# GLA heads of a hybrid mixer layer: the next head's projections and the previous head's output projection recorded between the steps of a head's scan

## Chip, cores and metric

One Trainium2 chip, eight NeuronCores. Every core runs the same program on its own share of the batch (two prompt sequences of 256 tokens and one sample of 1024 tokens, so 1536 tokens) with all weights; the cores exchange nothing. The metric is the device time of the slowest core in microseconds. Most executions of one kernel agree within a few tenths of a per cent.

## What is computed

One layer of a diffusion backbone: half-step SwiGLU FFN, then a mixer, then a second FFN and a final norm. The mixer adds gated linear attention (GLA, 4 heads) and Mamba-2 heads (SSD), which share one input and one output projection. The change touches GLA alone. Cut from the reference, for one direction:

```python
q, k, v, r, af, ab, z, xbc, dtf, dtb = split(h @ w_in)      # per head: q,k 128, v,r 256 wide
log_a = log_sigmoid(lr @ gla_w_a2[d] + gla_b_a[d]) / 16     # the gate, lr = af or ab
# chunked scan: S_t = diag(a_t) S_{t-1} + k_t^T v_t ; o_t = q_t S_t
q_i, k_i = q * exp(g - g_ref), k * exp(g_ref - g)           # g: cumulative log_a in a chunk
o = tril(q_i k_i^T) v + (q * exp(g)) S_before
S = S * exp(g_last) + (k * exp(g_last - g))^T v
o = rmsnorm(o_forward + o_backward) * silu(r)
x = x + gate * (concat(o, y_ssd) @ w_out)
```

## The kernel before

Activations lie with features on partitions: `xT` (residual, f32) and `hT` (normalised input, bf16) hold all 1536 tokens. The function `mixer_sg` runs twice, first for the small group (the two prompts, 512 tokens, NT = 512), then for the big group (the sample, NT = 1024). Each run does the GLA heads one after the other and then the SSD heads. NCK is the number of chunks of 128 tokens (4 or 8) and NTL the number of tiles of 512 (1 or 2).

For one GLA head the program records, in this order:

- **projections**: `qT` and `kT` (one accumulation of 8 matmuls of 512 columns for each tile, evicted by ScalarE with a scale), `ktok` (four chunks to a bank, evicted by VectorE), and for each chunk one accumulation of 8 matmuls for v and r side by side: VectorE evicts `vtok`, then ScalarE evicts `rs` with Silu. That is 14 accumulations in the big group, 7 in the small one.
- **gate**: small matmuls, then Exp and Ln on ScalarE, and the split into a high part `lh` and a low part `ll` on VectorE; 2·NCK/4 steps.
- **c2**: cumulative sums by matmul, two Exp (`Eqg`, `Ek`), three products on VectorE (`qi`, `ki`, `qg`) and a copy of the decay column (`dec`); NCK steps.
- **kst**: a matmul pair, one Exp, one product; 2·NCK/4 steps.
- **comb**: the masked scores; NCK/4 steps.
- **scan**: for each chunk and direction ScalarE stores the state, TensorE makes the update, VectorE adds it (in the big group 8 steps, in the small one 2 steps for two sequences).
- **g5**: the output. `g5_A` is the matmuls of two chunks; `g5_B` is Square twice, Ln, Exp on ScalarE, the norm and the product with `rs` on VectorE, four transposes on TensorE, and a copy to `oT` on ScalarE; NCK/2 steps. `oT` lies over `qT` and `kT`.
- **outproj**: one load of `w_out`, then 8·NTL accumulations of two matmuls, each added to `xT` by VectorE.

Each engine runs its instructions strictly in the order recorded here. The helper class `Prog` tracks reads and writes by pages of 512 bytes of SBUF and by banks of PSUM and puts semaphore waits ahead of an instruction; two readers of one PSUM bank are ordered too, which is why the Silu of a chunk waits for VectorE's copy of the same bank. `bank()` hands out all eight PSUM banks in turn. Weights come through four slots (`next_slot`, `load_slot`), loaded from GpSimd's queue as soon as a slot is free. All matmuls have line 138 of the profile, transposes 142, activations 159, tensor-tensor operations 162, scalar-tensor-tensor 179, ScalarE copies 184, VectorE copies 186, DMA issues 192. ScalarE's table loads (ACT_TABLE_LOAD) stand in no source line: they are put ahead of an activation whose function isn't in the table loaded last.

Of the kernel before, what the change touches and what calls it, by code (L numbers as in the profile page):

```python
# [6 lines left out]
F32 = mybir.dt.float32  # L7
BF16 = mybir.dt.bfloat16
AF = mybir.ActivationFunctionType
ALU = mybir.AluOpType  # L10
# [278 lines left out]
def build(stage=2, debug=False):  # L289
# [35 lines left out]
    with contextlib.ExitStack() as es:  # L325
# [196 lines left out]
        if stage >= 2:  # L522
# [75 lines left out]
            def mixer_sg(T0, NT, seqs, v, is2d):  # L598
# [52 lines left out]

                for h in range(4 if FLAGS["gla"] else 0):
                    MA.off = MA_sg
                    MM.off = 0
                    o_R1 = MA.off
                    qT = MA.take(NT, BF16)
                    kT = MA.take(NT, BF16)
                    ktok = MA.take(NCK * 128, BF16).rearrange("p (c f) -> p c f", f=128)
                    vtok = MA.take(NCK * 256, BF16).rearrange("p (c f) -> p c f", f=256)
                    rs = MA.take(NCK * 256, BF16).rearrange("p (c f) -> p c f", f=256)  # L660
                    o_l = [None, None]
                    lh = []
                    ll = []
                    for d in range(2):
                        MA.off = (MA.off + 511) // 512 * 512
                        o_l[d] = MA.base + MA.off
                        lh.append(MA.take(NCK * 128, BF16, align=2).rearrange("p (c f) -> p c f", f=128))
                        ll.append(MA.take(NCK * 128, BF16, align=2).rearrange("p (c f) -> p c f", f=128))
                    c3 = lambda: MA.take(NCK * 128, BF16).rearrange("p (c f) -> p c f", f=128)
                    qi = [c3(), c3()]  # L670
                    ki = [c3(), c3()]
                    qg = [c3(), c3()]
                    kst = [c3(), c3()]
                    comb = c3()
                    Sstore = [A.view(o_l[d], NCK * 256, BF16).rearrange("p (c f) -> p c f", f=256) for d in range(2)]
                    oT = A.view(MA.base + o_R1, 2 * NT, BF16).rearrange("p (j t) -> p j t", j=2)
                    qT3 = qT.rearrange("p (c t) -> p c t", t=128)
                    kT3 = kT.rearrange("p (c t) -> p c t", t=128)
                    dec = MM.take(2 * NCK, F32, align=256).rearrange("p (d c) -> p d c", d=2)
                    o_ph2 = MM.off  # L680
                    T_e = [MM.take(512, F32) for _ in range(2)]
                    T_l = [MM.take(512, F32).rearrange("p (c f) -> p c f", f=128) for _ in range(2)]
                    T_Eqg = [MM.take(512, F32).rearrange("p (c f) -> p c f", f=256) for _ in range(2)]
                    T_Ek = [MM.take(256, F32).rearrange("p (c f) -> p c f", f=128) for _ in range(2)]
                    T_kd = [MM.take(512, F32).rearrange("p (c f) -> p c f", f=128) for _ in range(2)]
                    sA = load_slot([w_in[:, h * 128:(h + 1) * 128], w_in[:, 512 + h * 128:512 + (h + 1) * 128]])
                    sB = load_slot([w_in[:, 1024 + h * 256:1024 + (h + 1) * 256],
                                    w_in[:, 2048 + h * 256:2048 + (h + 1) * 256]])
                    for tl in range(NTL):
                        for (dst, c0, sc_) in ((qT, 0, 128.0 ** -0.5), (kT, 128, 1.0)):  # L690
                            bk = bank()
                            for k in range(8):
                                P.mm(bk, sA[:, k, c0:c0 + 128], hT[:, k, T0 + tl * 512:T0 + (tl + 1) * 512],
                                     start=(k == 0), stop=(k == 7))
                            P.act(dst[:, tl * 512:(tl + 1) * 512], bk, AF.Copy, scale=sc_)
                    for c4 in range(NCK // 4):
                        bk = bank()
                        for cc in range(4):
                            c = c4 * 4 + cc
                            for k in range(8):  # L700
                                P.mm(bk[:, cc * 128:(cc + 1) * 128], hT[:, k, T0 + c * 128:T0 + (c + 1) * 128],
                                     sA[:, k, 128:256], start=(k == 0), stop=(k == 7))
                        P.copy(ktok[:, c4 * 4:c4 * 4 + 4, :], bk.rearrange("p (c f) -> p c f", f=128))
                    for c in range(NCK):
                        bk = bank()
# [4 lines left out]
                        P.act(rs[:, c, :], bk[:, 256:512], AF.Silu)  # L710
                    for d in range(2):
                        for c4 in range(NCK // 4):
                            bk = bank()
                            for cc in range(4):
# [9 lines left out]
                            P.copy(lh[d][:, c4 * 4:c4 * 4 + 4, :], lf)  # L724
                            P.tt(ll[d][:, c4 * 4:c4 * 4 + 4, :], lf, lh[d][:, c4 * 4:c4 * 4 + 4, :], ALU.subtract, eng="dve")
                    it = 0
                    for d in range(2):
                        for c2 in range(NCK // 2):
                            bk = bank()
                            bk3 = bk.rearrange("p (c f) -> p c f", f=256)  # L730
# [10 lines left out]
                            P.tt(ki[d][:, cs_, :], kT3[:, cs_, :], Ek, ALU.mult)  # L741
                            P.tt(qg[d][:, cs_, :], qT3[:, cs_, :], Eqg[:, :, 128:256], ALU.mult, eng="dve")
                            P.copy(dec[:, d, cs_], Eqg[:, :, LASTCOL[d]], eng="dve")
                    it = 0
                    for d in range(2):
                        for c4 in range(NCK // 4):
                            bk = bank()
                            P.mm(bk.rearrange("p (c f) -> p c f", f=128), D2b[d], lh[d][:, c4 * 4:c4 * 4 + 4, :],
# [6 lines left out]
                            P.tt(kst[d][:, c4 * 4:c4 * 4 + 4, :], ktok[:, c4 * 4:c4 * 4 + 4, :], kd, ALU.mult)  # L755
                    MM.off = o_ph2
                    T_cF = MM.take(512, F32).rearrange("p (c f) -> p c f", f=128)
                    T_cB = MM.take(512, F32).rearrange("p (c f) -> p c f", f=128)
                    for c4 in range(NCK // 4):
                        bF = bank()  # L760
                        bB = bank()
                        for cc in range(4):
# [6 lines left out]
                             MASKB[1].unsqueeze(1).to_broadcast([128, 4, 128]), ALU.mult)  # L769
                        P.tt(comb[:, c4 * 4:c4 * 4 + 4, :], T_cF, T_cB, ALU.add, eng="dve")  # L770
                    Sst = [[MM.take(256, F32) for _ in range(2)] for _ in range(len(seqs))]
                    for si, (cs, init, oidx) in enumerate(seqs):
# [6 lines left out]
                    for i in range(nstep):  # L779
                        for si, (cs, init, oidx) in enumerate(seqs):  # L780
                            for d in range(2):
# [3 lines left out]
                                if init != "zero" and i == len(cs) - 1:  # L785
                                    continue
                                bk = bank()
                                P.mm(bk[:, 0:256], kst[d][:, c, :], vtok[:, c, :])
                                P.stt(S, S, dec[:, d, c:c + 1], bk[:, 0:256], ALU.mult, ALU.add)
                    for si, (cs, init, oidx) in enumerate(seqs):  # L790
# [3 lines left out]
                    T_on = [MM.take(512, F32).rearrange("p (c f) -> p c f", f=256) for _ in range(2)]  # L794
                    T_og = [MM.take(512, BF16).rearrange("p (c f) -> p c f", f=256) for _ in range(2)]
                    T_junk = MM.take(256, F32)
                    T_sq = [MM.take(8, F32, align=512) for _ in range(2)]
                    oT4 = oT.rearrange("p j (c t) -> p j c t", t=128)
# [14 lines left out]
                    def g5_B(c2):  # L813
# [10 lines left out]
                        og = T_og[par]  # L824
                        P.tt(og, on, rs[:, c2 * 2:c2 * 2 + 2, :], ALU.mult, eng="dve")
                        bt = BT_.next().bitcast(BF16)
# [353 lines left out]
```

How the kernel before makes its waits and increments, by code:

```python
        def run(name, eng):  # L207
            for op in self.ops[name]:
                for (kind, key, val) in op.deps:
                    if kind == "e":
                        eng.wait_ge(esem[key], sig[key][val])
                    else:
                        eng.wait_ge(key.sem, 16 * (val if key.serial else key.n))
                ins = op.fn(eng)
                if op.chan is not None:
                    ins.then_inc(op.chan.sem, 16)
                elif op.signal:
                    ins.then_inc(esem[name], 1)
            if name == "sp":
                for ch in chans:
                    if ch.n:
                        eng.wait_ge(ch.sem, 16 * ch.n)
```

## Time and profile before

| | |
|---|---|
| median of 3 runs | 2255.79 us (2241.43 to 2327.95) |
| the profiled execution | 2244.28 us, its slowest core's span 2242.7 us |
| spans of the eight cores | 2231.7 to 2242.7 us |
| TensorE / VectorE / ScalarE busy in the span | 1629.7 / 952.0 / 694.0 us |
| table loads on ScalarE | 32, 41.1 us |

Busy times are sums over a span with stages of quite different limits; the GLA part of the small group lies at about 534 to 735 us of the span, that of the big group at about 1000 to 1360 us. The slowest core's trace is read throughout. The granted clock is a share of full speed: 1.00 is 2.4 GHz, 0.50 is 1.2 GHz; a value between is a mixture over the stretch.

### The profile page before, as it was taken

How to read it: one execution, taken by the hardware profiler on the slowest of the kernel's cores; microseconds unless marked ns; L12 is line 12 of the kernel's file. 1: busy time of each engine (PE TensorE's matmuls, PEld its weight loads, DVE VectorE, ACT ScalarE, POOL GpSimd, SP SyncE). 2: the span in 40 equal slices, each digit the busy share in tenths (PEclk: the TensorE clock that was granted, in tenths of full speed). 3: DMA queues.
4: the chain of work that ended last, by engine and by line, in shares of the span. 5: the costliest groups of instructions: out<-in, count | busy, mean ns of one | idle time of the engine just before them, and what ended most of it. 6: DMA issues, size and time to landing. Idle time of an engine off the chain costs nothing.

```text
span 2242.7 us, 28779 instructions; the slowest of 8 cores (2231.7 to 2242.7 us)
## 1 busy us (share of the span) xinstructions
PE 1629.7 (73%) x8792; PEld 803.8 (36%) x8792; DVE 952.0 (42%) x1975; ACT 694.0 (31%) x1548; POOL 132.9 (6%) x150
## 2 busy tenths in 40 slices
PE   1469999986657465567748659567765569999994
PEld 1224444432333232324324323333333224444442
DVE  0131211123655465635456454777387542121114
ACT  0261111025433333314253352433433352111006
POOL 1001111101000000001000000000000000000000
PEclk9589999996777666668768769677857689999996
DMA  9807678714434302024203213001300123443412
GB/s 153 158 10 104 89 101 95 65 13 53 61 57 59 58 8 45 13 17 67 29 15 43 26 32 47 6 1 22 45 1 1 20 38 39 56 51 34 47 11 113
DMA packets 184763, 106.64 MB, mean 48 GB/s; under 512 B 77686, under 2 KB 179367, under 8 KB 184616
## 3 DMA queue, kind: packets, MB, share of 16 engines
q0 software_dynamic: 170368, 85.28, 31.1%
q1 hardware_dynamic: 14248, 19.53, 2.6%
q8 instruction: 76, 1.25, 0.2%
q14 instruction: 71, 0.58, 0.1%
HBM read 179.57 MB, written 10.49 MB: 85 GB/s over the span
## 4 chain that ended last, share of the span: by engine, by line
PE 61%; DVE 14%; issue 8%; ACT 8%; DMA 7%; DVEq 1%; ACTq 0%; SPq 0%; POOL 0%; POOLq 0%
PE PS L138 59%; DVE SB L162 8%; ACT SB L159 6%; DVE SB L179 5%; PE PS L142 2%; DMA SB<-w_mod 2%; DMA SB<-xin 2%; DMA nss<-SB 2%; ACT SB L184 1%; DVE SB L186 1%; ACT L159 1%; DMA SB<-ss 1%; DMA y<-SB 1%; DVEq L211 0%; DMA SB<-w_in 0%
## 5 line engine op out<-in xcount | busy, mean ns | idle before, releaser
L138 PE MATMUL PS<-SB 128*128 128x512 bf16 (+4 forms) x8238 | 1548.4, 343 | 428.5 <-DVE SB L179 136.9
L138 PEld LDWEIGHTS PS<-SB 128*128 128x128 bf16 x8238 | 740.1, 105 | 1228.6 <-issue 659.8
L159 ACT ACTIVATE SB<-PS 128x512 f32<-128x512 f32 (+5 forms) x456 | 223.4, 509 | 663.4 <-PE PS L138 610.7
L162 DVE TENSOR_TENSOR SB<-SB 128x512 f32<-128x512 f32 (+5 forms) x498 | 279.6, 597 | 111.6 <-ACT SB L159 96.9
L162 DVE TENSOR_TENSOR SB<-SB,PS 128x512 bf16<-128x512 f32 (+1 forms) x224 | 153.5, 687 | 372.6 <-PE PS L138 362.6
L179 DVE SCALAR_TENSOR_TENSOR SB<-PS,SB 128x512 f32<-128x512 f32 (+1 forms) x216 | 141.6, 688 | 318.8 <-PE PS L138 245.4
L159 ACT ACTIVATE SB<-SB 128x512 bf16<-128x512 f32 (+6 forms) x310 | 168.3, 594 | 343.9 <-DVE SB L179 163.6
L142 PE MATMUL PS<-SB 128*128 128x128 bf16 (+2 forms) x554 | 86.6, 316 | 174.9 <-DVE SB L162 76.7
L159 ACT ACTIVATE SB<-PS,SB 128x128 f32<-128x128 f32 (+1 forms) x420 | 132.1, 400 | 139.2 <-PE PS L138 71.4
L179 DVE SCALAR_TENSOR_TENSOR SB<-SB 128x128 bf16<-128x128 f32 (+3 forms) x435 | 143.4, 386 | 62.5 <-ACT SB L159 51.4
L142 PEld LDWEIGHTS PS<-SB 128*128 128x128 bf16 (+2 forms) x554 | 64.7, 151 | 200.5 <-issue 199.0
L184 ACT COPY SB<-PS 128x512 bf16<-128x512 bf16 (+1 forms) x78 | 44.6, 590 | 195.7 <-PE PS L142 184.4
L186 DVE COPY SB<-PS 128x512 f32<-128x512 f32 (+3 forms) x71 | 39.8, 564 | 132.5 <-PE PS L142 75.1
L184 ACT CAST SB<-SB 128x256 bf16<-128x256 f32 (+1 forms) x144 | 65.0, 478 | 91.1 <-DVE SB L162 49.5
L186 DVE CAST SB<-PS 128x256 bf16<-128x256 f32 (+2 forms) x66 | 32.7, 496 | 118.6 <-PE PS L138 118.6
L192 POOL DMA_DIRECT2D SB<-w_in x52 | 45.8, 883 | 572.4 <-PE PS L138 446.4
L192 POOL DMA_DIRECT2D SB<-ffn_w_in x44 | 38.5, 875 | 690.7 <-PE PS L138 568.5
L162 DVE TENSOR_TENSOR SB<-PS,SB 128x512 f32<-128x512 f32 (+2 forms) x92 | 50.0, 576 | 65.2 <-PE PS L138 64.5
L159 ACT ACT_TABLE_LOAD x32 | 41.1, 1283 | 57.3 <-DVE SB L186 41.6
L179 DVE SCALAR_TENSOR_TENSOR SB<-SB,PS 128x256 f32<-128x256 f32 (+1 forms) x112 | 54.0, 516 | 6.9 <-ACT SB L159 2.1
L171 DVE TENSOR_SCALAR SB<-SB 128x128 bf16<-128x128 bf16 (+2 forms) x148 | 30.7, 250 | 61.1 <-PE PS L138 53.7
L184 ACT CAST SB<-PS 128x512 bf16<-128x512 f32 x36 | 21.0, 589 | 54.5 <-DVE SB L171 39.4
(16 smaller groups left out, 110.1 us busy)
## 6 DMA issues: line engine op xcount, KB each, us to landing
SB<-ffn_w_in POOLq DMA_DIRECT2D x44, 512.0 KB, 7.1
SB<-w_mod POOLq DMA_DIRECT2D x18, 1024.0 KB, 14.9
SB<-ffn_w_out POOLq DMA_DIRECT2D x16, 704.0 KB, 9.5
SB<-w_in POOLq DMA_DIRECT2D x16, 512.0 KB, 7.2
SB<-w_in POOLq DMA_DIRECT2D x8, 1024.0 KB, 10.0
SB<-xin SPq DMA_DIRECT2D x12, 512.0 KB, 8.3
SB<-w_in POOLq DMA_DIRECT2D x24, 256.0 KB, 5.2
y<-SB SPq DMA_DIRECT2D x12, 512.0 KB, 2.7
```

Of the source, the lines that this page charges most:

```text
L138: self.record("pe", lambda e: e.matmul(out, lhsT, rhs, start=start, stop=stop), [lhsT, rhs] + ([] if start else []), [out])
L142: self.record("pe", lambda e: e.transpose(out, in_, ident), [in_, ident], [out])
L159: self.record("act", lambda e: e.activation(out, in_, func, **kw), reads, writes)
L162: self.record(eng, lambda e: e.tensor_tensor(out, in0, in1, op), [in0, in1], [out])
L171: self.record(eng, lambda e: e.tensor_scalar(out, in0, s1, None, op0), reads, [out])
L179: self.record(eng, lambda e: e.scalar_tensor_tensor(out, in0, scalar, in1, op0, op1), reads, [out])
L184: self.record("act", lambda e: e.copy(out, in_), [in_], [out])
L186: self.record(eng, lambda e: e.tensor_copy(out, in_), [in_], [out])
L192: self.record(q, lambda e: e.dma_start(out=out, in_=in_), [in_], [out], chan=chan)
```

## The change

The buffers of the projections (`qT`, `kT`, `ktok` with `oT` over them, and `vtok`, `rs`) are doubled, by the head's parity. The code of one head is split into three Python generators: `gen_proj` (the projections; one yield for each accumulation), `gen_outproj` (one yield for each accumulation) and `gen_main` (gate to g5; one yield for each step). At every yield of `gen_main(h)` one item of the chain "output projection of head h−1, then projections of head h+1" is recorded. The items left over when a head's main ends follow there. The projections of head 0 come first, alone, and the output projection of head 3 last, alone. The main steps use PSUM banks 0 to 4, the items banks 5 to 7. The copy of `dec` goes from VectorE to ScalarE. The `eng="dve"` that is dropped elsewhere is the default anyway.

Steps of the big group: 4 gate, 8 c2, 4 kst, 2 comb, 8 scan, 4 g5, that is 30 yields, against 16 + 14 items. Steps of the small group: 2, 4, 2, 1, 2, 2, that is 13, against 8 + 7.

```diff
-                for h in range(4 if FLAGS["gla"] else 0):
...
+                for par_ in range(2):
+                    MA.off = (MA.off + 511) // 512 * 512
+                    o_r1 = MA.base + MA.off
+                    qT_ = MA.take(NT, BF16)
+                    kT_ = MA.take(NT, BF16)
+                    ktok_ = MA.take(NCK * 128, BF16).rearrange("p (c f) -> p c f", f=128)
+                    R1.append((qT_, kT_, ktok_, A.view(o_r1, 2 * NT, BF16).rearrange("p (j t) -> p j t", j=2)))
+                    vtok_ = MA.take(NCK * 256, BF16).rearrange("p (c f) -> p c f", f=256)
+                    rs_ = MA.take(NCK * 256, BF16).rearrange("p (c f) -> p c f", f=256)
+                    R2.append((vtok_, rs_))
...
+                HB = Rot([PSB[5], PSB[6], PSB[7]])
+                MB = Rot([PSB[0], PSB[1], PSB[2], PSB[3], PSB[4]])
+
+                def gen_proj(h):
+                    qT, kT, ktok, _ = R1[h % 2]
+                    vtok, rs = R2[h % 2]
...
                     for c in range(NCK):
-                        bk = bank()
+                        bk = HB.next()
                         for k in range(8):
                             P.mm(bk, hT[:, k, T0 + c * 128:T0 + (c + 1) * 128], sB[:, k, :],
                                  start=(k == 0), stop=(k == 7))
                         P.copy(vtok[:, c, :], bk[:, 0:256])
                         P.act(rs[:, c, :], bk[:, 256:512], AF.Silu)
+                        yield
+
+                def gen_outproj(h):
+                    oT = R1[h % 2][3]
+                    so, sch = next_slot()
+                    svo = A.view(so, 2 * 1024, BF16).rearrange("p (k c) -> p k c", k=2)
+                    P.dma("pool", svo, w_out[h * 256:(h + 1) * 256, :].rearrange("(k p) c -> p k c", p=128), sch)
+                    for m in range(8):
+                        for tl in range(NTL):
+                            bk = HB.next()
+                            for kk in range(2):
+                                P.mm(bk, svo[:, kk, m * 128:(m + 1) * 128], oT[:, kk, tl * 512:(tl + 1) * 512],
+                                     start=(kk == 0), stop=(kk == 1))
+                            xs = xT[:, m, T0 + tl * 512:T0 + (tl + 1) * 512]
+                            P.stt(xs, bk, gatT[:, 1, m, v:v + 1], xs, ALU.mult, ALU.add)
+                            yield
...
-                            P.copy(dec[:, d, cs_], Eqg[:, :, LASTCOL[d]], eng="dve")
+                            P.copy(dec[:, d, cs_], Eqg[:, :, LASTCOL[d]], eng="act")
+                            yield
...
-                    outproj([oT[:, 0, :], oT[:, 1, :]], h * 256, 2)
+                        yield
...
+                if NH:
+                    drain(gen_proj(0))
+                for h in range(NH):
+                    heavy = []
+                    if h >= 1:
+                        heavy.append(gen_outproj(h - 1))
+                    if h + 1 < NH:
+                        heavy.append(gen_proj(h + 1))
+                    hv = chain(*heavy)
+                    hv_alive = True
+                    for _ in gen_main(h):
+                        if hv_alive:
+                            try:
+                                next(hv)
+                            except StopIteration:
+                                hv_alive = False
+                    if hv_alive:
+                        drain(hv)
+                if NH:
+                    drain(gen_outproj(NH - 1))
```

## Rows read from the trace of the kernel before

**Rows 1.** The page: busy time by engine, the clock in 40 slices, the table loads.

```profile
PE 1629.7 (73%) x8792; PEld 803.8 (36%) x8792; DVE 952.0 (42%) x1975; ACT 694.0 (31%) x1548; POOL 132.9 (6%) x150
...
PEclk9589999996777666668768769677857689999996
...
L159 ACT ACT_TABLE_LOAD x32 | 41.1, 1283 | 57.3 <-DVE SB L186 41.6
```

**Rows 2.** One big-group head by stretch: stretch, length, engines' busy time, clock, DMA share, GB/s.

```profile
1089.10:1098.90 9.80, 9.80 (x34) 3.92 (x35) 8.18 (x12) 0.00 (x0) 0.00 (x0) 0.73 0.00 0
1098.90:1123.60 24.70, 24.70 (x171) 13.34 (x169) 7.68 (x15) 6.36 (x12) 4.22 (x5) 1.00 0.58 64
1124.00:1130.30 6.30, 3.42 (x30) 2.57 (x28) 2.83 (x6) 5.79 (x11) 0.00 (x0) 0.85 0.54 85
1130.30:1141.20 10.90, 7.20 (x45) 4.00 (x43) 10.80 (x37) 7.83 (x19) 0.00 (x0) 0.81 0.09 26
1141.20:1143.10 1.90, 0.37 (x1) 0.10 (x1) 1.71 (x3) 1.79 (x4) 0.00 (x0) 0.50 0.02 4
1143.10:1147.40 4.30, 2.12 (x7) 0.73 (x7) 3.99 (x8) 0.00 (x0) 0.00 (x0) 0.50 0.00 0
1147.40:1155.50 8.10, 2.82 (x9) 0.88 (x10) 6.20 (x15) 5.61 (x14) 0.00 (x0) 0.50 0.00 1
1155.50:1175.90 20.40, 7.18 (x38) 4.32 (x39) 6.27 (x12) 7.48 (x28) 0.00 (x0) 0.50 0.00 0
```

**Rows 3.** Timeline (start, length, instruction) of that head's outproj and projections.

```profile
1090.21 11.60 DVE L179 SCALAR_TENSOR_TENSOR SB<-PS,SB 128x512 f32<-128x512 f32 x16 [2.77 <-PE PS L138]
...
1111.04 0.42 DVE L186 CAST SB<-PS 128x256 bf16<-128x256 f32 x1 [1.03 <-PE PS L138]
1111.54 1.28 ACT L159 ACT_TABLE_LOAD   x1 [5.21 <-DVE SB L186]
1112.76 0.42 DVE L186 CAST SB<-PS 128x256 bf16<-128x256 f32 x1 [1.30 <-PE PS L138]
...
1122.70 0.70 POOL L192 DMA_DIRECT2D SB<-w_out  x1 [6.04 <-PE PS L138]
...
1123.64 0.39 ACT L159 ACTIVATE SB<-PS 128x256 bf16<-128x256 f32 x1 [1.34 <-PE PS L138]
1124.04 1.28 ACT L159 ACT_TABLE_LOAD   x1
1125.34 0.60 ACT L159 ACTIVATE SB<-PS 128x512 f32<-128x512 f32 x1
```

**Rows 4.** Timeline of the same head: two c2 steps, one g5 period.

```profile
1132.93 1.09 DVE L162 TENSOR_TENSOR SB<-SB 128x256 bf16<-128x256 bf16 x3
...
1134.01 1.09 DVE L162 TENSOR_TENSOR SB<-SB 128x256 bf16<-128x256 bf16 x3
...
1164.87 0.59 PE L142 MATMUL PS<-SB 128*128 128x128 bf16 x4 [2.85 <-DVE SB L162]
...
1165.54 0.59 ACT L184 COPY SB<-PS 128x512 bf16<-128x512 bf16 x1 [2.60 <-PE PS L142]
1166.03 0.39 ACT L159 ACTIVATE SB<-PS 128x256 f32<-128x256 f32 x1
...
1169.69 0.58 PE L142 MATMUL PS<-SB 128*128 128x128 bf16 x4 [2.96 <-DVE SB L162]
```

**Rows 5.** ScalarE's timeline after the second FFN: six Squares, then Ln.

```profile
2182.37 3.23 ACT L159 ACTIVATE SB<-SB 128x512 bf16<-128x512 f32 x6 [4.12 <-PE PS L138]
2186.19 1.28 ACT L159 ACT_TABLE_LOAD   x1 [0.60 <-PE PS L138]
```

**Rows 6.** Timeline, a small-group head: first gate Exp, outproj's start, next head's first gate Exp.

```profile
554.73 0.60 ACT L159 ACTIVATE SB<-PS 128x512 f32<-128x512 f32 x1
...
581.60 18.82 PE L138 MATMUL PS<-SB 128*128 128x512 bf16 x112 [0.82 <-ACT SB L184]
...
601.71 0.60 ACT L159 ACTIVATE SB<-PS 128x512 f32<-128x512 f32 x1
```

More of the change, by code:

```diff
@@ L650, in outproj @@
                                 P.stt(xs, bk, gatT[:, 1, m, v:v + 1], xs, ALU.mult, ALU.add)
-                for h in range(4 if FLAGS["gla"] else 0):
[L653 to L685, printed above, removed]
@@ new lines, in mixer_sg @@
+                o_l = [None, None]
+                lh = []
+                ll = []
+                for d in range(2):
+                    MA.off = (MA.off + 511) // 512 * 512
+                    o_l[d] = MA.base + MA.off
+                    lh.append(MA.take(NCK * 128, BF16, align=2).rearrange("p (c f) -> p c f", f=128))
+                    ll.append(MA.take(NCK * 128, BF16, align=2).rearrange("p (c f) -> p c f", f=128))
+                c3 = lambda: MA.take(NCK * 128, BF16).rearrange("p (c f) -> p c f", f=128)
@@ new lines, in mixer_sg @@
+                qi = [c3(), c3()]
+                ki = [c3(), c3()]
+                qg = [c3(), c3()]
+                kst = [c3(), c3()]
+                comb = c3()
+                Sstore = [A.view(o_l[d], NCK * 256, BF16).rearrange("p (c f) -> p c f", f=256) for d in range(2)]
+                dec = MM.take(2 * NCK, F32, align=256).rearrange("p (d c) -> p d c", d=2)
+                o_ph2 = MM.off
+                T_e = [MM.take(512, F32) for _ in range(2)]
+                T_l = [MM.take(512, F32).rearrange("p (c f) -> p c f", f=128) for _ in range(2)]
@@ new lines, in mixer_sg @@
+                T_Eqg = [MM.take(512, F32).rearrange("p (c f) -> p c f", f=256) for _ in range(2)]
+                T_Ek = [MM.take(256, F32).rearrange("p (c f) -> p c f", f=128) for _ in range(2)]
+                T_kd = [MM.take(512, F32).rearrange("p (c f) -> p c f", f=128) for _ in range(2)]
+                MM.off = o_ph2
+                T_cF = MM.take(512, F32).rearrange("p (c f) -> p c f", f=128)
+                T_cB = MM.take(512, F32).rearrange("p (c f) -> p c f", f=128)
+                Sst = [[MM.take(256, F32) for _ in range(2)] for _ in range(len(seqs))]
@@ new lines, in mixer_sg @@
+                T_on = [MM.take(512, F32).rearrange("p (c f) -> p c f", f=256) for _ in range(2)]
+                T_og = [MM.take(512, BF16).rearrange("p (c f) -> p c f", f=256) for _ in range(2)]
+                T_junk = MM.take(256, F32)
+                T_sq = [MM.take(8, F32, align=512) for _ in range(2)]
+                HB = Rot([PSB[5], PSB[6], PSB[7]])
[3 more added lines that the diff above has]
+                    vtok, rs = R2[h % 2]
@@ L728, in mixer_sg @@
                         for c2 in range(NCK // 2):
-                            bk = bank()
+                            bk = MB.next()
                             bk3 = bk.rearrange("p (c f) -> p c f", f=256)
@@ L746, in mixer_sg @@
                         for c4 in range(NCK // 4):
-                            bk = bank()
+                            bk = MB.next()
                             P.mm(bk.rearrange("p (c f) -> p c f", f=128), D2b[d], lh[d][:, c4 * 4:c4 * 4 + 4, :],
@@ L755, in mixer_sg @@
                             P.tt(kst[d][:, c4 * 4:c4 * 4 + 4, :], ktok[:, c4 * 4:c4 * 4 + 4, :], kd, ALU.mult)
-                    MM.off = o_ph2
-                    T_cF = MM.take(512, F32).rearrange("p (c f) -> p c f", f=128)
-                    T_cB = MM.take(512, F32).rearrange("p (c f) -> p c f", f=128)
+                            yield
                     for c4 in range(NCK // 4):
-                        bF = bank()
-                        bB = bank()
+                        bF = MB.next()
+                        bB = MB.next()
                         for cc in range(4):
@@ L769, in mixer_sg @@
                              MASKB[1].unsqueeze(1).to_broadcast([128, 4, 128]), ALU.mult)
-                        P.tt(comb[:, c4 * 4:c4 * 4 + 4, :], T_cF, T_cB, ALU.add, eng="dve")
-                    Sst = [[MM.take(256, F32) for _ in range(2)] for _ in range(len(seqs))]
+                        P.tt(comb[:, c4 * 4:c4 * 4 + 4, :], T_cF, T_cB, ALU.add)
+                        yield
                     for si, (cs, init, oidx) in enumerate(seqs):
@@ L793, in mixer_sg @@
                                 P.dma("sp", nsg_out[oidx, d, h], Sst[si][d], och)
[L794 to L797, printed above, removed]
                     oT4 = oT.rearrange("p j (c t) -> p j c t", t=128)
@@ L839, in mixer_sg, with drain, chain @@
                         g5_B(c2)
-                    outproj([oT[:, 0, :], oT[:, 1, :]], h * 256, 2)
+                        yield
+                def drain(gen):
+                    for _ in gen:
+                        pass
+                def chain(*gens):
+                    for g_ in gens:
+                        for _ in g_:
+                            yield
+                if NH:
[18 more added lines that the diff above has]
+                    drain(gen_outproj(NH - 1))
                 MA.off = MA_ssd0
```

27 lines of the change are left out of this document (20 added, 7 removed).

## The prediction

> **What bounds the kernel now.** I read the page first, for the share of each engine and for the clock. TensorE is busy 73% of the span and its clock is at 9 to 10 tenths in the FFNs and at 6 to 8 in the mixer in the middle [rows 1]: that is the part the change touches. Then I cut one GLA head of the big group by stage: the eight rows are outproj, projections, gate, c2, kst, comb, scan and g5 [rows 2]. The reader is to see a different limit in nearly every line. In the projections TensorE is busy all 24.7 us at full clock. The output projection takes 9.8 us; VectorE's 16 additions take 11.60 us, 0.725 each [rows 3]. In c2 VectorE is busy 10.80 of 10.90 us, and it has nearly nothing free in kst and comb either (1.71 of 1.90, 3.99 of 4.30). The scan is a ping-pong between VectorE (6.20) and ScalarE (5.61 of 8.10). In g5 nobody is busy (TensorE 7.18, VectorE 6.27, ScalarE 7.48 of 20.40): it is a chain of latencies, 4.82 us from one transpose group to the next [rows 4]. From kst on the clock is granted at 0.50, the 1.2 GHz level.
>
> A head's **main** (first gate Exp to the end of g5) is 1125.34 to 1175.9, 50.6 us. Its **heavy part** (outproj start 1089.1 to the next first gate Exp, 1125.34) is 36.2 us [rows 2, 3]. In the small group they are 26.9 and 20.1 us [rows 6]. The stretch that changes is 4 mains and 3 heavy parts: 4 × 50.6 + 3 × 36.2 = 311.0 and 4 × 26.9 + 3 × 20.1 = 167.9 us. Head 0's projections and head 3's output projection stay alone. Were all heavy parts hidden, 3 × 36.2 + 3 × 20.1 = 169 us would go.
>
> **Where each item lands.** An item costs nothing only where its own engine is free. The 30 yields of the big group fix this. Heads 1 and 2: the 16 outproj items lie in gate, c2 and kst, the q, k and ktok items and four v/r items in comb and scan, the last four v/r items in g5. Head 0 has projections alone: q and k in gate, ktok in two c2 steps, then the eight v/r items in six c2 steps and two kst steps. Head 3 has outproj alone.
>
> **Table switches.** A v/r item ends with a Silu. The load ahead of Silu begins only when what Silu waits for has come: VectorE's copy starts at 1111.04, the load at 1111.54. From the last Silu (1123.64) to the load is 0.40 us and on to Exp 1.30 [rows 3]. Squares need no load after Silu, Ln does [rows 5]. So a Silu between Exps costs two loads in ScalarE's order. By counting: big group, head 0 has 16, heads 1 and 2 have 10 each (one at the first Silu in the scan, one before each of four Ln, four before the g5 Silus, one for the next head's Exp), plus 2 at the start: 38 where there were 8. Small group: 2 + 8 + 4 + 4 = 18 where there were 8. The page should show 72 loads instead of 32 [rows 1].
>
> The row prices a switch at 1.30 us, since the load starts 0.01 us after the Silu ends. The Trainium skill (ScalarE: Activation LUTs, What ACT_TABLE_LOAD costs) gives the same 1283 ns for the load but adds a drain of about 1380 ns to each switch, and its rule (Table sets: the hidden batching unit) is to batch by set, which this change undoes; this trace shows no such drain. By the Trainium skill's figure 40 more switches would cost some 55 us more than by the row.
>
> **Head 0, big group.** In a c2 step with a v/r item ScalarE's order is Exp, Exp, `dec`, Silu. VectorE's copy for the item stands behind the three products, which need both Exps. Estimate from Exp's start: 0.7 until the products (Exp's 0.60 [rows 3] and a semaphore), 1.0 for them [rows 4], 0.50 to the load, 1.3 for it, 0.4 for Silu, 1.3 for the next load: 5.2 us, where the step now is 1.08 (1132.93 to 1134.01) [rows 4]. Six steps add 24.8 us; two kst steps, one product instead of three, are 4.8 instead of about 0.64 and add 8.3. TensorE's 1.72 us per item (from cast to cast [rows 3]) hide in that. The four q/k items put an eviction of 0.6 us on ScalarE, which sets the pace in gate: +2.4. The two ktok items make TensorE the limit (1.7 + 0.5 against 1.08): +2.3. Main 0 is 50.6 + 24.8 + 8.3 + 2.4 + 2.3 = 88.4.
>
> **Heads 1 and 2, big group.** (a) The 16 additions fall on a VectorE that is full: +11.6, where the separate outproj cost 9.8 (the little that the `dec` copies give back I leave out). Nothing is gained. (b) Ten items under comb and scan make TensorE the limit: 10 × 1.72 plus the stages' own matmuls (2.12 + 2.82 at 1.2 GHz, so 2.5 at 2.4) is 19.7 against 12.4 now; TensorE is about 2 us ahead at the start (three banks for items), so +5.3. At 1.2 GHz it would be 34.4 + 4.9 − 14.4 = +25. I take +6: in c2, where TensorE is two thirds busy, the clock is already 0.81 [rows 2], and here it has no pause. (c) In g5 the item's matmuls come after the transposes in TensorE's order, its Silu after the copy to `oT` in ScalarE's, and the next Squares behind the Silu. From the transposes' start: 0.6, then 1.7 (or 3.4 at 1.2 GHz), 0.2 + 0.5 to the load, 1.3, 0.4: the Squares start at 4.7 or 6.4 us, now at 1.16 [rows 4]; another 1.3 for the load before Ln. So a period grows by 4.8 to 6.5 us, three times; the first Ln adds 1.3; the last item with Silu and the load back to Exp adds 4.6 to 6.3 ahead of the next head. Sum 20.3 to 27.1; TensorE pauses here, so I take the middle, 23.7. Main 1 and main 2 are 50.6 + 11.6 + 6 + 23.7 = 91.9. Main 3 is 50.6 + 11.6 = 62.2.
>
> Sum: 88.4 + 2 × 91.9 + 62.2 = 334.4, against 311.0: **+23.4 us**.
>
> **Small group.** Main 0: two gate items 1.2, ktok 1.1, three c2 steps 12.4, one kst step 4.2: 26.9 + 18.9 = 45.8. Mains 1 and 2: eight additions 5.8; three items under comb and scan between 0 and 3 × 1.72 (taken 2); one g5 period 4.8 to 6.5; at the end three v/r items in a row, 5.2 to 10.3 us of TensorE, with Silu and load 6.8 to 11.9; taken 5.6 + 9: 49.3 each. Main 3: 32.7. Sum 45.8 + 98.6 + 32.7 = 177.1 against 167.9: **+9.2 us**. Together **+32.6 us**.
>
> **The rest** I cost at nothing. `dec` on ScalarE: 48 copies of some 0.2 us, in gaps while VectorE is the limit; uncovered 10 us. Weights: GpSimd's queue issues in program order as slots free; the next `w_out` load is issued at 1122.70, a whole main before its use [rows 3], and the new order keeps one head of lead; a load late by its landing would cost some 5 us a head. SyncE's state loads stay in main's order. A wait for one of the three item banks falls where VectorE or ScalarE is already the limit.
>
> **Rivals.** *The items run at 1.2 GHz* (slower than before). Interleaving takes the dense stretch at 1.00 away and spreads its matmuls over stretches that now have 0.50 [rows 2]. If that holds under comb and scan, (b) is +25 instead of +6 and (c) 27.1: +22.4 for each of two heads, and in the small group about +6 for each: 2244 + 33 + 57 = 2334. It passes 2% as soon as a third of this comes. For it: every stage from kst on is at 0.50. Against: those stages have TensorE busy a third to a half, with the items it is full.
>
> *The switches are not paid* (faster). If the program's loads came ahead of the waits, or fewer were needed, 40 × 1.28 = 51 us and the Silu's waits go: 2244 + 33 − 60 to 70, about 2212. Against: the load in [rows 3] starts after the wait, and each of the eight heads has its two.
>
> *It does what it says.* With the 169 us hidden but for VectorE's 16 additions a head, 3 × 11.6 + 3 × 5.8 = 52 us, the time is 2244 − 117 = 2127. The Trainium skill (Perfetto Trace Analysis, Optimization Strategy) holds that interleaving regimes with different bottlenecks can pay. For it: TensorE idles two thirds of the scan and g5. Against: an in-order ScalarE, and the full VectorE.
>
> *A switch costs twice the load*, because ScalarE must run empty when work is queued on both sides of it: 40 × 1.28 us [rows 1] more on ScalarE's chain, 2277 + 51 = 2328. Against: in [rows 3] it costs 1.30.
>
> **How the numbers follow.** The profiled execution took 2244.28 us (span 2242.7 and 1.6 around it); with +33 it is 2277. The median shown is 11.5 us above it; from there it is 2288. I predict 2282, in the middle. Chances: my sum, from −1% to +2%, 0.63; items at 1.2 GHz 0.22; switches not paid 0.06; does what it says 0.05; switch at twice 0.04. About 2% (45 us) can be told from no change. Slower by more is the first and last rival, with 0.26; faster by more is the third and a little of the second, 0.07; the rest, 0.67, is within. The range reaches up to the 1.2 GHz case, 2334, and down to 2225, where the low ends hold (c at 20.3, b at +3) and half of the second rival.
>
> **What would show it.** Right: 72 table loads; in head 0 a c2 period of about 5.2 us with two loads in it; g5 periods of 9.5 to 11.3 us in heads 1 and 2 and 4.8 in head 3; c2 steps of 1.8 us under outproj; comb and scan with TensorE full. Wrong: g5 periods near 4.8, fewer loads, a clock of 0.50 under comb and scan, or weights that land late.

## The result and the profile after

The changed kernel takes 2271.81 us (median of 18 runs, 2269.68 to 2396.77) against 2255.95 us for 18 runs of the kernel before: **1.0% slower**, ratio 1.01, 95% interval 1.0073 to 1.0128. The forecast was 2282 us, within 2%. In some executions of either kernel the four cores of one half of the chip are slowed; the ratios leave those runs out, the medians of all runs do not. In the later batches the kernel before has medians of 2242 to 2245 us, so the experiments below set 2271.8 us against those.

The profiled execution took 2270.49 us, 26.2 us more than the one before. Its page:

```profile
span 2268.9 us, 28651 instructions; the slowest of 8 cores (2262.6 to 2268.9 us)
...
PE 1635.4 (72%) x8792; PEld 799.8 (35%) x8792; DVE 943.8 (42%) x1927; ACT 748.3 (33%) x1636; POOL 132.8 (6%) x150
...
L159 ACT ACT_TABLE_LOAD x72 | 92.4, 1283 | 89.6 <-DVE SB L186 72.7
```

The first thing to see, beside [rows 1], is the last line: 72 table loads where there were 32, and 51 us more of them. ScalarE is 54 us busier, TensorE and VectorE are as busy as before. Then the main of head 1 of the big group by stage (gate, c2, kst, comb, scan, g5, and what is left over after g5; the columns are those of [rows 2]):

```profile
1124.63:1132.20 7.57, 7.57 (x37) 3.58 (x36) 5.66 (x10) 4.91 (x8) 0.00 (x0) 0.50 0.00 0
1132.20:1147.00 14.80, 11.28 (x54) 5.40 (x52) 14.70 (x35) 8.72 (x26) 0.00 (x0) 0.88 0.07 20
1147.00:1152.00 5.00, 4.31 (x31) 2.31 (x32) 5.00 (x9) 1.46 (x3) 0.90 (x1) 1.00 0.15 11
1152.00:1156.20 4.20, 4.20 (x24) 2.06 (x22) 3.89 (x7) 1.88 (x5) 0.88 (x1) 1.00 0.51 49
1156.20:1170.80 14.60, 13.29 (x115) 8.37 (x113) 8.74 (x21) 8.16 (x21) 1.75 (x2) 1.00 0.51 55
1170.80:1209.80 39.00, 14.72 (x63) 7.04 (x64) 7.54 (x15) 17.20 (x38) 0.00 (x0) 0.62 0.11 13
1209.80:1216.83 7.03, 7.03 (x29) 2.70 (x26) 0.42 (x1) 3.54 (x5) 0.70 (x1) 0.50 0.46 77
```

VectorE has no gap in c2 and kst (19.70 of 19.80 us): the additions lie on a full engine. Under comb and scan TensorE is 17.49 of 18.80 us busy and its clock is granted at 1.00, where it was 0.50 in [rows 2]. In g5, 39.0 us instead of 20.4, nobody is busy: TensorE 14.72, ScalarE 17.20, at a clock of 0.62. A second chain of latencies has been laid into the first.

Head 0's c2, where a projection item ends in Silu (timeline: start, length, instruction, idle time before it):

```profile
1049.53 0.41 DVE L186 CAST SB<-PS 128x256 bf16<-128x256 f32 x1
1050.02 1.28 ACT L159 ACT_TABLE_LOAD   x1 [1.25 <-DVE SB L186]
1051.32 0.38 ACT L159 ACTIVATE SB<-PS 128x256 bf16<-128x256 f32 x1
1051.72 1.28 ACT L159 ACT_TABLE_LOAD   x1
1053.02 0.87 ACT L159 ACTIVATE SB<-PS 128x512 f32<-128x512 f32 x2
...
1055.22 1.28 ACT L159 ACT_TABLE_LOAD   x1 [1.25 <-DVE SB L186]
```

From one load ahead of Silu to the next are 5.20 us, with a load on each side of Silu; the step was 1.08 us [rows 4]. The load starts only 0.08 us after VectorE's copy ends: it stands behind the wait. From Silu's end to Exp are 1.32 us although both were in ScalarE's order. The drain that the Trainium skill (ScalarE: Activation LUTs, What ACT_TABLE_LOAD costs) adds to the 1283 ns does not show here.

One g5 period of head 1, to be set beside [rows 4]:

```profile
1187.35 0.58 PE L142 MATMUL PS<-SB 128*128 128x128 bf16 x4 [6.35 <-DVE SB L162]
1187.73 3.88 PE L138 MATMUL PS<-SB 128*128 128x512 bf16 x14
1188.03 0.59 ACT L184 COPY SB<-PS 128x512 bf16<-128x512 bf16 x1 [2.60 <-PE PS L142]
1191.07 0.42 DVE L186 CAST SB<-PS 128x256 bf16<-128x256 f32 x1 [3.86 <-PE PS L138]
1191.57 1.28 ACT L159 ACT_TABLE_LOAD   x1 [2.96 <-DVE SB L186]
...
1194.29 1.28 ACT L159 ACT_TABLE_LOAD   x1
...
1198.11 0.58 PE L142 MATMUL PS<-SB 128*128 128x128 bf16 x4 [6.49 <-DVE SB L162]
```

ScalarE copies `oT`, waits 2.96 us for the item's matmuls and VectorE's copy, loads, does Silu and the Squares, loads again for Ln. The transposes come 10.76 us apart, where it was 4.82.

The first gate Exp of each head (ScalarE's timeline) and the start of head 3's output projection (TensorE's) cut the big group into mains:

```profile
1035.52 0.60 ACT L159 ACTIVATE SB<-PS 128x512 f32<-128x512 f32 x1
...
1124.63 0.60 ACT L159 ACTIVATE SB<-PS 128x512 f32<-128x512 f32 x1 [1.25 <-PE PS L138]
...
1216.83 0.60 ACT L159 ACTIVATE SB<-PS 128x512 f32<-128x512 f32 x1
...
1308.22 0.60 ACT L159 ACTIVATE SB<-PS 128x512 f32<-128x512 f32 x1
```

```profile
1367.74 7.44 PE L138 MATMUL PS<-SB 128*128 128x512 bf16 x21 [0.40 <-ACT SB L184]
```

The same two ends in the kernel before (head 0's first gate Exp, head 3's output projection):

```profile
1038.45 0.60 ACT L159 ACTIVATE SB<-PS 128x512 f32<-128x512 f32 x1
...
1347.22 28.01 PE L138 MATMUL PS<-SB 128*128 128x512 bf16 x122 [0.82 <-ACT SB L184]
```

| big group | main 0 | main 1 | main 2 | main 3 | sum | before | difference |
|---|---|---|---|---|---|---|---|
| forecast | 88.4 | 91.9 | 91.9 | 62.2 | 334.4 | 311.0 | +23.4 |
| measured | 89.1 | 92.2 | 91.4 | 59.5 | 332.2 | 308.8 | +23.4 |

In the small group the mains are 44.7, 44.2, 46.2 and 31.5 us, 166.6 together, against 164.7 before (554.73 [rows 6] to 719.40): +1.9. The two ends after, and the end before:

```profile
555.04 0.60 ACT L159 ACTIVATE SB<-PS 128x512 f32<-128x512 f32 x1
...
721.60 4.00 PE L138 MATMUL PS<-SB 128*128 128x512 bf16 x9 [0.82 <-ACT SB L184]
```

```profile
719.40 19.82 PE L138 MATMUL PS<-SB 128*128 128x512 bf16 x82 [0.82 <-ACT SB L184]
```

Together +25.3 of the span's +26.2 us.

### The profile page after: what moved, and what is told of

Its sections match the earlier page's. It is cut to its first block, busy times and chain, and to the rows that moved or that the text cites. A ratio compares the mean times of both kernels' runs of the same rounds, so it can differ in the third digit from the quotient of the medians.

```text
span 2268.9 us, 28651 instructions; the slowest of 8 cores (2262.6 to 2268.9 us)
## 1 busy us (share of the span) xinstructions
PE 1635.4 (72%) x8792; PEld 799.8 (35%) x8792; DVE 943.8 (42%) x1927; ACT 748.3 (33%) x1636; POOL 132.8 (6%) x150
## 4 chain that ended last, share of the span: by engine, by line
PE 59%; DVE 15%; ACT 9%; issue 9%; DMA 7%; DVEq 0%; ACTq 0%; SPq 0%; POOL 0%; POOLq 0%
PE PS L138 57%; DVE SB L162 8%; ACT SB L159 6%; DVE SB L179 6%; ACT L159 2%; PE PS L142 2%; DMA SB<-w_mod 2%; DMA nss<-SB 2%; DMA SB<-xin 2%; DVE SB L186 1%; ACT SB L184 1%; DMA y<-SB 1%; DMA SB<-ss 1%; DVEq L211 0%; DMA SB<-w_in 0%
## 5 line engine op out<-in xcount | busy, mean ns | idle before, releaser
L138 PE MATMUL PS<-SB 128*128 128x512 bf16 (+5 forms) x8238 | 1555.1, 344 | 417.1 <-DVE SB L179 143.9
L138 PEld LDWEIGHTS PS<-SB 128*128 128x128 bf16 (+1 forms) x8238 | 736.2, 105 | 1226.1 <-issue 679.8
L159 ACT ACT_TABLE_LOAD x72 | 92.4, 1283 | 89.6 <-DVE SB L186 72.7
## 6 DMA issues: line engine op xcount, KB each, us to landing
SB<-w_in POOLq DMA_DIRECT2D x8, 1024.0 KB, 10.5
```

What stands on the lines that cost most here:

```text
L138: self.record("pe", lambda e: e.matmul(out, lhsT, rhs, start=start, stop=stop), [lhsT, rhs] + ([] if start else []), [out])
L159: self.record("act", lambda e: e.activation(out, in_, func, **kw), reads, writes)
```

## The experiments

The theory: the v/r items cost what they cost because an in-order ScalarE must wait for each and switch tables twice in the middle of a chain (c2 of head 0, g5 of heads 1 and 2), and the output projection gains nothing because it lies on VectorE. The rivals: the clock, lost when the dense stretches go; the loss of the dense stretches itself, whatever lies in them; a switch that costs twice the load. Ratios are to the kernel before in the same batch of runs.

**The switches, in either kernel.** Silu is replaced by Copy, once in the changed kernel, once in the one before, so `rs` holds r instead of silu(r) (the activation is left out, its instruction stays):

```diff
-                        P.act(rs[:, c, :], bk[:, 256:512], AF.Silu)
+                        P.act(rs[:, c, :], bk[:, 256:512], AF.Copy)
```

> The changed kernel with Copy in place of Silu at the eviction of r (the Silu is left out of the result; nothing is put in its place). Theory (the table switches in ScalarE's order hold the chain): 72 loads become 16, a c2 step of head 0 falls from 5.2 to about 2.6 us, a g5 period of heads 1 and 2 from 10.8 to about 8.2; big group 20.8 + 2 x 11.7 us less, small group about 20 less, some 65 us in all, so about 2207. Rival (the queue order, the clock and the full VectorE cost the time, the loads lie in gaps): within 10 us of the changed kernel's 2272.

> The kernel before with Copy in place of Silu at the eviction of r (Silu left out), the partner of the same edit in the changed kernel (2206.7). Theory: a head's two loads are on the path with about one, 8 x 1.3 us less than the kernel before: 2230 to 2236, so without switches interleaving as it was recorded gains about 1.2%. Rival: with the Silu gone the kernel before gains as much as the changed one did (65 us), 2180, and interleaving is worth nothing.

Measured: 2206.7 us in the changed kernel, 0.9834 (0.9817 to 0.9852), with 16 loads; 2233.53 us in the kernel before, 0.9961 (0.9947 to 0.9976). The switches cost 65 us in the new order and 8.5 in the old (2241.98 in that batch); 65 us for 56 loads fewer is 1.16 us a load, less than one load's length. Since not every load need lie on the chain, this mean alone doesn't rule out twice the load; the 1.32 us from Silu to Exp do. Without the switches the interleaving would gain 1.2% (2206.7 against 2233.5), a sixth of the 169 us that it set out to hide. ScalarE in head 0's c2, and two copies to `oT` in g5 of head 1, without Silu:

```profile
1035.31 1.15 ACT L159 ACTIVATE SB<-PS 128x256 bf16<-128x256 f32 x3 [1.27 <-DVE SB L186]
...
1037.81 1.15 ACT L159 ACTIVATE SB<-PS 128x256 bf16<-128x256 f32 x3 [1.27 <-DVE SB L186]
...
1142.73 0.59 ACT L184 COPY SB<-PS 128x512 bf16<-128x512 bf16 x1 [2.40 <-PE PS L142]
...
1151.16 0.59 ACT L184 COPY SB<-PS 128x512 bf16<-128x512 bf16 x1 [2.71 <-PE PS L142]
```

The c2 step falls from 5.20 to 2.50 us, about two loads; it is still not 1.08, since ScalarE's eviction waits for VectorE's copy. The g5 periods are 7.5, 8.2 and 8.4 us: of the 6 us by which a period grew, the item's matmuls and eviction are some 3 and the switches the rest.

**Nothing interleaved, with the buffers and banks of the change.** Each heavy part is drained ahead of the main:

```diff
                     hv = chain(*heavy)
+                    drain(hv)
```

> The changed kernel with its doubled buffers, its 5 and 3 PSUM banks and dec on ScalarE, but with every item recorded before the main it was interleaved with, so that the order is that of the kernel before. Theory (interleaving alone is the cost): within 0.5% of the kernel before, 2245 to 2265, 32 loads. Rival (three item banks, the moved buffers or dec cost the time): as slow as the changed kernel, 2265 to 2280.

Measured: 2251.34 us, 1.0032 (1.002 to 1.0045). The page has 28 loads, not the 32 expected, because the edit also moves the projections one head ahead: those of heads 0 and 1 stand together ahead of main 0, and main 3 follows the output projection of head 2 with no projections between. So this is close to the order of before, not the same. The kernel before has 2243.58 us in this batch, so of the 28 us up to 2271.8 the interleaving makes about 20. Where the rest, about 8 us, lies is open. One place that is slower is between output projection and projections: from the first of the 16 additions to the first cast of `ktok` are 18.7 and 19.1 us in the two places of the big group where they follow each other, against 17.3, 16.6 and 16.3 in the kernel before. That three banks for the items instead of eight cause this was not tested. It cannot be most of the 8 us: from the last transposes ahead of the big group's GLA to the last of head 3 are 368.5 us against 367.1 (median of the eight cores).

**All Silus of a head at once.** `rs` is evicted by Copy, and one Silu runs over the whole of it between c2 and kst of its own head (nothing is left out):

```diff
+                    P.act(rs, rs, AF.Silu)
                     it = 0
```

> The changed kernel with r evicted by Copy as bf16 and one Silu over the whole rs of a head, in place, recorded after its last c2 step: two loads a head as before (32 in all), the items where the change put them. Theory: the gain of the run without Silu, less two loads and one long Silu a head (2.6 + 1.9 us in the big group, 2.6 + 1.0 in the small one, partly beside a full VectorE): 2220 to 2235, so 1 to 1.5% faster than the kernel before. Rival (loads lie in gaps): 2270 or more, since a long Silu comes in addition.

Measured: 2228.88 and 2226.59 us, some 0.993 of before; two runs give no interval (the median of all four is 2275.36). The loads are 32. ScalarE at the end of c2:

```profile
1119.20 1.28 ACT L159 ACT_TABLE_LOAD   x1
1120.49 1.91 ACT L159 ACTIVATE SB<-SB 128x2048 bf16<-128x2048 bf16 x1
1122.41 1.28 ACT L159 ACT_TABLE_LOAD   x1
```

A head now pays 4.5 us for its Silus; eight such groups are 36 us at most (those of the small group are half as wide), and the time is 21 us above that of the kernel without Silu, 2206.7. The order of the items is the one of the change, so it is the switches, by their number and their places, and not the moved matmuls, that turn its gain into a loss.

**The output projection alone, projections as in the change.** Its items are recorded ahead of the main, and the projection items stay at the steps where they were:

```diff
-                        heavy.append(gen_outproj(h - 1))
+                        drain(gen_outproj(h - 1))
...
+                        if hv_alive and (h == 0 or yi >= 8 * NTL):
```

> The changed kernel with the output projection of head h-1 recorded alone ahead of head h's main; the projection items stay at the same yields (in comb, scan and g5 for heads 1 and 2). Theory (the additions fall on a full VectorE, so interleaving outproj gains nothing): within 10 us of the changed kernel, 2262 to 2280. Rival (interleaving hides outproj's 9.8 and 6 us a head): 3 x 10 + 3 x 6 us more, about 2320.

Measured: 2272.01 us, 1.0128 (1.011 to 1.0146): the changed kernel's time. From the last transposes of one head to those of the next are 86.8 and 91.2 us, against 87.1 and 91.4 in the changed kernel. Interleaving the output projection gives back nothing of its 9.8 us [rows 2]: VectorE does 16 additions in either place.

**The v/r items out of g5, then out of head 0's c2 as well.** In the first kernel heads 1 to 3 draw what is left of their items between scan and g5; in the second head 0's items moreover start only after kst:

```diff
+                        if h >= 1 and yi >= y_g5 - 1:
+                            drain(hv)
```

```diff
+                        if yi >= y_g5 - 1:
+                            drain(hv)
+                        elif hv_alive and (h >= 1 or yi >= y_kst):
```

> The changed kernel with one edit: in heads 1 to 3 what is left of the items after the last scan step is recorded there, ahead of g5; head 0 keeps its v/r items in c2 and kst (16 loads in the big group, 8 in the small). Theory: heads 1 and 2 of the big group fall from 92 to about 75 us, the small group by some 5; 2233, that is 39 less than the changed kernel and about 30 more than the run that moves head 0's items too. Rival: no gain, 2265 to 2280.

> The changed kernel, Silu and all, with the places of the projection items alone changed: in head 0 they begin only at the first comb step, and in every head what is left after the last scan step is recorded there, ahead of g5. No v/r item stands among Exps or Lns any more: 32 loads (or one or two more). Theory: head 0 of the big group falls from 89.1 to about 67 us, heads 1 and 2 from 92 to about 75 (four items of 1.73 us now stand alone, three g5 periods go back from 10.9 to 4.8 us and the tail from 7.6 to 1.3); small group some 12 us less; in all 68 us less than the changed kernel, 2204. Rival (a g5 without items leaves the vector engines idle as long, and the items alone cost as much): no better than 2250.

Measured: the first 2222.75 and 2225.37 us, 0.992 (0.9899 to 0.9941), with 52 loads (the median of all four is 2262.45); the second 2189.8 us, 0.9768 (0.975 to 0.9785), with 32. So the v/r items in g5 and behind it cost 48 us in heads 1 and 2 of both groups, and those in head 0's c2 and kst 34. The second was 14 us better than expected: main 0 is 63.6 us instead of 67, main 1 73.4 instead of 75, and the small group gains 19 us instead of 12. Main 1 of the second kernel (gate to kst, comb and scan with the drained items, g5):

```profile
1079.30:1106.00 26.70, 21.77 (x112) 10.24 (x111) 24.68 (x51) 14.93 (x36) 0.90 (x1) 0.82 0.04 11
1106.00:1131.20 25.20, 25.20 (x181) 14.50 (x180) 14.81 (x32) 11.64 (x28) 3.29 (x4) 1.00 0.56 63
1131.20:1151.00 19.80, 5.27 (x33) 3.29 (x32) 6.46 (x13) 8.44 (x29) 0.03 (x1) 0.63 0.16 27
```

In the middle line all 24.7 us of projections [rows 2] and the 12.4 us of comb and scan fit into 25.2 us, TensorE busy throughout: there the interleaving does what it says. In g5 the chain is back at its old length.

**Every item where its own engine is idle.** q and k of a head in its own gate, `ktok` and v/r of the next head under comb and scan, the output projection four items a step in g5:

```diff
+                        if yi < y_gate:
+                            take(qk, 1)
+                        elif y_kst <= yi < y_g5:
+                            take(kv, 1)
+                            if yi == y_g5 - 1:
+                                drain(kv)
+                        elif yi >= y_g5:
+                            take(op, 4)
```

> Each item where its own engine has time: q and k items in the head's own gate, ktok and v/r items of the next head in comb and scan (the rest ahead of g5), the previous head's outproj in g5, four items a step, where VectorE is idle 3.0 of 4.8 us. 32 loads. Theory: big-group mains of about 62, 68, 68 and 59 us where the changed kernel has 89, 92, 91 and 60, one projection stretch 7 us shorter; small group about 28 us less; in all 2163, 3.6% faster than the kernel before. Rival (in-order queues lose in g5 what they gain in c2: the additions stand ahead of the norm, TensorE is cold): g5 periods of 8 us or more and 2200.

Measured: 2190.51 us (2188.2 over the runs in the ratio), 0.9758 (0.974 to 0.9777): faster than both kernels, yet some 25 us behind what I expected and no better than the kernel above. Three views show time that I had not counted. Its gate up to the third of four steps, the rest of the gate, and its g5 (windows of main 1):

```profile
1079.60:1090.00 10.40, 10.40 (x40) 4.16 (x39) 2.23 (x4) 4.88 (x8) 0.00 (x0) 0.59 0.01 2
1090.00:1094.00 4.00, 4.00 (x32) 2.61 (x31) 2.29 (x5) 3.03 (x7) 0.79 (x2) 1.00 0.22 66
1126.30:1149.40 23.10, 11.24 (x58) 5.44 (x58) 14.45 (x24) 8.32 (x29) 0.00 (x0) 0.85 0.00 0
```

With q and k in it TensorE is full in the gate, but for the first 10.4 us at a clock of 0.59, right behind a g5 with its pauses, and only then at 1.00; three of the gate's four steps take 10.4 us, where the whole gate was 6.3 in [rows 2]. G5, with four additions a step, is 23.1 us long instead of 20.4. In the small group TensorE waits for weights, and the queue on GpSimd shows that their load was issued after 30.60 us of waiting for TensorE (two timelines):

```profile
644.87 10.29 PE L138 MATMUL PS<-SB 128*128 128x512 bf16 x48 [7.33 <-DMA SB<-w_in]
```

```profile
630.33 0.88 POOL L192 DMA_DIRECT2D SB<-w_in  x1 [30.60 <-PE PS L138]
```

The q/k weights are held one head longer, until the gate, and so the slot comes free late. That belongs to this order of loads, and my sum did not foresee it. Ahead of the big group's head 0, too, TensorE waits twice for weights (7.72 and 4.67 us; in the kernel above once, 6.16), and the 7 us that a shorter projection stretch was to save there don't come: from the last transposes before it to the first gate Exp are 61.0 us, against 59.7 in the kernel above. How the 25 us divide was not measured by itself.

**The two good places together.** Projections under comb and scan with the rest ahead of g5, the output projection four items a step in g5. For that `oT` has two buffers of its own and `qT`, `kT`, `ktok` one; to make room the gate's bias is a 17th row of the gate's matmul, so 96 small matmuls go as well:

```diff
+                        if y_kst <= yi < y_g5:
+                            next(pj, None)
+                            if yi == y_g5 - 1:
+                                drain(pj)
+                        elif yi >= y_g5:
+                            for _ in range(4):
+                                next(op, None)
```

> All projection items in comb and scan, the rest ahead of g5, as in the run without v/r items in c2 and g5 (2190); and the previous head's outproj in g5, four items a step, as in the run by idle engine, but with the q and k items out of the cold gate. For that oT has two buffers of its own and q, k and ktok one; the gate's bias is folded into its matmul as a 17th row (half as many gate matmuls, the room of the bias for oT). Weights are one head ahead again. Theory: main of heads 1 and 2 of the big group falls from about 74 to 67 us (11.6 leave VectorE's full stages, 3 to 4 come to g5), head 3 from 60 to 55, the small group some 10 less in all: 2160, 3.6% faster than the kernel before. Rival (g5 pays for the additions what gate to kst save, as the run by idle engine seemed to show): 2180 to 2195.

Measured: 2168.49 us, 0.9645 (0.9607 to 0.9684), **3.5% faster than the kernel before**. Main 1 (the three stretches as above):

```profile
1071.20:1090.50 19.30, 15.10 (x80) 8.31 (x78) 16.94 (x39) 14.65 (x37) 0.00 (x0) 0.72 0.05 15
1090.50:1114.00 23.50, 23.50 (x166) 13.28 (x164) 12.02 (x27) 10.83 (x27) 2.06 (x3) 1.00 0.38 46
1114.00:1138.50 24.50, 13.45 (x62) 6.16 (x60) 15.34 (x25) 8.48 (x29) 0.39 (x1) 0.75 0.13 22
```

Gate to kst falls from 26.7 to 19.3 us, near its old 17.8, and g5 grows from 19.8 to 24.5 (transposes 6.0 to 6.4 us apart for 4.82). The last four additions come after g5: from the last transposes (1138.48) to the next first gate Exp (1143.11) are 4.6 us, where the kernel above has 1.6. So the additions cost 7.7 us in and behind g5, where VectorE is idle, and 8.9 where it is full: main 1 gains only 1.5 us by the move, 71.9 for 73.4, and 67 was expected. Main 3 gains 7 us and the small group 4.

Another 7.3 us lie ahead of the big group's first main and aren't the interleaving's. With the bias folded, its load no longer waits for TensorE, and the weights behind it on GpSimd's queue are issued earlier. GpSimd and TensorE in the kernel above, then GpSimd here, where TensorE goes on without a pause from 954.53 to 1004.83:

```profile
970.78 0.51 POOL L192 DMA_DIRECT2D SB<-gla_b_a  x1 [13.67 <-PE PS L138]
```

```profile
977.84 37.51 PE L138 MATMUL PS<-SB 128*16 128x512 bf16 x288 [6.16 <-DMA SB<-w_in]
```

```profile
957.28 0.51 POOL L192 DMA_DIRECT2D SB<-gla_b_a  x1 [2.12 <-DMA SB<-gla_w_a]
```

From the last transposes before it to the first gate Exp of head 0 are 59.7 us in the kernel above and 52.3 here. The whole came within 9 us of the 2160 expected partly by luck, since the expectation had no such term; without it the time would be some 2176 us (an estimate), still below the rival's 2180 to 2195. How much the smaller gate gives by itself was not measured.

## Why the prediction was right

**The big group's sum held, stage by stage.** (a) Gate to kst of main 1 took 27.4 us against 17.8: +9.6, forecast +11.6. So an addition costs 0.6 us, not 0.725. VectorE's steps in c2 (addition, three products) show it:

```profile
1137.01 1.08 DVE L162 TENSOR_TENSOR SB<-SB 128x256 bf16<-128x256 bf16 x3
1138.02 0.74 DVE L179 SCALAR_TENSOR_TENSOR SB<-PS,SB 128x512 f32<-128x512 f32 x1
1138.68 1.08 DVE L162 TENSOR_TENSOR SB<-SB 128x256 bf16<-128x256 bf16 x3
```

From products to products are 1.67 us, where I had 1.8: the addition takes 0.66 from start to start, and the products, without the copy of `dec`, 1.01 where the step was 1.08 [rows 4]. (b) Comb and scan took 18.8 us against 12.4: +6.4, forecast +6. (c) G5 with what follows took 46.0 us against 20.4: +25.6, forecast 23.7 between 20.3 and 27.1. Head 0's c2 period came out at 5.20 us, and head 3, without items in g5, kept its 4.8. That the difference of the four mains fits to 0.1 us is luck on top: in main 1 (a) is 2.0 us below its forecast and (c) 1.9 above, main 3 is 2.7 below, and the 311.0 us that I took for before were 2.2 too high, as was the forecast for after.

**The small group was the term that was mis-sized**: +1.9 us measured, +9.2 forecast. The additions with the items under comb and scan cost 5.5 to 5.8 us a head (7.8 forecast), which is 4.3 of the 7.3 us; main 0 grew by 17.8 us (18.9 forecast). The g5 period and the tail, between the last transposes and the next gate Exp, were as forecast in main 2, and some 2 us shorter in main 1. Main 2's two transpose groups:

```profile
668.99 0.59 PE L142 MATMUL PS<-SB 128*128 128x128 bf16 x4 [3.05 <-DVE SB L162]
...
679.38 0.59 PE L142 MATMUL PS<-SB 128*128 128x128 bf16 x4 [7.01 <-DVE SB L162]
```

They stand 10.4 us apart, where it was 4.7. I also took head 0's main, 26.9 us, for all four heads, where the later ones are 25.3 to 25.8; that makes the sum of before too high as well, 167.9 for 164.7, so 3 of the 10.5 us by which 177.1 misses the 166.6 cancel. The forecast of 2277 us for the profiled execution is 6.5 above the measured one, all of it by this term. The predicted median, 2282, is 10 above the measured one: the rest is half of the 11.5 us between profile and median of the kernel before, which I added; in the changed kernel the two are 1.3 apart.

**The rivals.** *Items at 1.2 GHz*: false under comb and scan (1.00), where most of its price lay. In g5, with the clock at 0.62, it was true: an item's eight matmuls take 3.0 to 3.4 us there, against 1.72 in the dense stretch [rows 3]. One of them in the chain that ended last:

```profile
1198.69 3.43 PE PS L138 x8
```

For the four items of a main that is some 6 of the 25.6 us, an estimate from these numbers; (c) came out nearer its 27.1 end. Without switches a period is still 2.7 to 3.6 us longer than 4.82. *Switches not paid*: false by 72 loads and by 65 us. It put the time at 2212 were they free; the kernel without Silu takes 2206.7, so the price was right although the condition wasn't met. *Twice the load*: false, 1.32 us from Silu to Exp with work on both sides. *It does what it says*, 2127 us: false for this order. That the rule I set beside it (the Trainium skill, Perfetto Trace Analysis, Optimization Strategy) can hold, the last kernel shows: 3.5%, or by estimate 3.2% without its earlier weights, with the projections where TensorE is half idle, and no Silu in another chain.

**Where the 169 us went.** Main 1 hides a heavy part of 36.2 us and grows by 41.6: 9.6 on a full VectorE, 6.4 on a full TensorE, 25.6 in g5's chain. Over all heads the Silu's switches took 65 us, and the output projection's items gave back what they hid. The orders in steps: as changed 2272, without v/r in heads 1 and 2's g5 2224, without v/r in head 0's c2 and kst either 2190, with the output projection in g5 2168.

## What to carry to other kernels

Before work is interleaved, write down for each item every engine that it uses, the eviction included, and put it only where all of them are idle; "TensorE is idle there" was true of g5 and cost 48 us, because TensorE and ScalarE, each in its order, had to take the item's matmuls and its Silu into g5's chain. Count the table switches of the new order by hand: a Silu between Exps is two loads, 2.6 us, and a chain pays both. And look at what an item leaves behind: the q and k items in the gate held a weight slot, so later weights came late, and a gate that no longer follows the dense projections had a clock of 0.50 to 0.59 instead of 0.85.

## What was not expected of the chip

A stretch in which TensorE was busy throughout did not run at full speed for that: in the gate of the order by idle engine the first 10.4 us, all of them busy, had a granted clock of 0.59, right behind g5, and the next 4 us 1.00; in the changed kernel comb and scan, behind a busy kst, had 1.00. Its main 1 shows the same in its gate: busy all 7.57 us at 0.50, the 1.2 GHz level, behind g5, against 0.85 behind the dense projections in [rows 2].
